# Forgetting attention: forget sums carried in the low queries' product, values high and low in one weight tile

## The chip, the cores and the metric

One core of one Trainium2 chip runs the whole program. The metric is the time of one execution on the device in microseconds (us), taken as the median of several runs. Smaller is better. TensorE (PE in the rows) does the matrix products and the transposes, VectorE (DVE), ScalarE (ACT) and GpSimd (POOL) the elementwise work, and SyncE (SP) issues the DMA transfers.

## What is computed

The program is two transformer blocks on 512 tokens of width 1024, all in f32. The part that the change touches is the second attention of the first block, with 8 heads of width 64, a forget gate per head, and causal softmax:

```python
log_f = log_sigmoid(f_logit + b_forget)            # (1, 512, 8)
F = cumsum(log_f, axis=1).transpose(0, 2, 1)       # forget sums of the 8 heads
z = einsum('bhtd,bhsd->bhts', q, k) * 64 ** -0.5
z = z + F[..., :, None] - F[..., None, :]
z = where(s <= t, z, -1e30)
y_b = einsum('bhts,bhsd->bhtd', softmax(z), v)
y_b = (y_b * silu(z_b)) @ w_o_fox
```

F of the query is the same for all keys of a row, so it drops out of the softmax. Only -F of the key has to be added to the scores.

## The kernel before

All products are made in fp32r from two parts: each f32 operand is split into a high part (rounded to fp32r) and a low part (the rest), and a product is high x high + high x low + low x high. Weights come in 201 "units" of 128x1024 through a ring of four tiles; for each, ScalarE rounds the high part (`refill` -> `hi`, tile wh) and GpSimd subtracts the low part (`low`, tile wl). The order of work is written out by hand: one program per engine, with signals (semaphores) between them. An engine does its own list strictly in order.

The second attention runs after the first one ("a") and is called "b". Its values are projected by `vproj("b", ...)` (TensorE) into banks 2 to 5; ScalarE copies each bank to VBh (`vproj` in its program), VectorE subtracts the low part into VBl (`v_low`). Between the four steps of that projection TensorE computes the forget sums (`forget`), and VectorE writes -F into the tile FT: rows 0 to 7 hold the high parts of the 8 heads, rows 64 to 71 the low parts.

Heads come in pairs c = 0 to 3, with x = 0 or 1 in the pair. For each head the tile Q2[p][x] holds the high queries twice (once in each half of the 128 partitions), K2[p][x] the high keys in the head's own half and the low keys in the other half, and QL0[p][x] the low queries in the own half and zeros in the other one. For each block i of 128 queries (i = 3, 2, 1, 0, with 512, 384, 256 and 128 keys) `qk_b` on TensorE issues three fp32r products and a bf16 mask into bank 2+i. The first gives high x high + high x low, the second low x high, and the third selects the head's row of FT by a one-hot column of the constants (72 rows of contraction):

```python
pe.mm(PS[b][:, 0:n], Q2[p][x][:, w], K2[p][x][:, 0:n], True, False)
pe.mm(PS[b][:, 0:n], QL0[p][x][:, w], K2[p][x][:, 0:n], False, False)
pe.mm(PS[b][:, 0:n], conr[0:72, CO + h:CO + h + 1].to_broadcast([72, 128]), FT[0:72, 0:n], False, False)
```

VectorE takes the row maxima (tile stat), ScalarE does exp and the division (tm<-ps,stat and tm<-tm,stat), TensorE transposes (`turn_b`), ScalarE and VectorE split the transposed probabilities into PTh and PTl, and `pv_b` multiplies with the values: for each of four key blocks j, with 512, 384, 256 and 128 queries, three products into bank 6+h%2. The weights are the 128 columns of a head *pair*, so of the 128 rows that come out only the 64 of the head are used. `gate_y` on VectorE multiplies these with silu(z) and every second head splits the result for the output projection.

For each head TensorE's list is `turn_b(h)`, then half a unit or a whole unit or two half units of projections, `qk_b(h+1)`, `pv_b(h)`, and more projections (of the gates, `gate`, and of the next pair's q, k and z, `beside_a` and `beside_b`). For the last pair (heads 6 and 7) only the gates' units 14 and 15 are left: between `turn_b(7)` and `pv_b(7)` TensorE has half a unit, 12 products of 512 columns. ScalarE's list for a head is `turn_b(h)` (the PTh copies), the high parts of q or k, `qk_b(h+1)` (exp and division), for odd h the silu of z, and `gate(h+8)` (the eviction ge<-ps and the refill of a wh tile). VectorE's is `turn_b(h)` (PTl), the low parts of q or k (`qk_low`), the maxima and reciprocals of head h+1, `gate_y(h)` and `gate_add(h)` (two steps of a matrix-vector product).

Of the kernel before, what the change touches and what calls it, by code (L numbers as in the profile page):

```python
# [43 lines left out]
def constants():  # L44

    i = np.arange(128)
    c = {
        "ident": np.eye(128),
        "tri8": np.where(i[:, None] >= i[None, :], -8.0, 0.0),
        "m8": np.full((128, 128), -8.0),  # L50
        "o1024": np.full((128, 128), 2.0 ** -10),
        "o128": np.full((128, 128), 2.0 ** -7),
        "o512": np.full((128, 128), 2.0 ** -9),
        "triu": np.where(i[:, None] <= i[None, :], 1.0, 0.0),
        "one": np.ones((128, 128)),
    }
    rot = np.zeros((128, 128))
    for g in (0, 64):
        for j in range(8):
            rot[g + 8 + j, g + j] = 1.0  # L60
            rot[g + j, g + 8 + j] = 1.0
    c["rot"] = rot
    out = np.zeros((128, NCON), np.float32)
    for n, name in enumerate(CONSTS):
        o = n * 128 + (16 if n >= N_R else 0)
        out[:, o:o + 128] = c[name]
    o = N_R * 128
    for h in range(8):
        out[h, o + h] = 1.0
        out[64 + h, o + h] = 1.0  # L70
# [174 lines left out]
def build(nc, args):  # L245
# [50 lines left out]
    VAh = at("vah", [P, 4, T], F32R)  # L296
    VAl = at("val", [P, 4, T], F32R)
    vb0 = off[0]
    VBh = at("vbh", [P, 4, T], F32R)
    VBl = at("vbl", [P, 4, T], F32R)  # L300
# [22 lines left out]
    SZ = [at(f"sz{i}", [P, T], F32) for i in range(2)]  # L323
    FT = at("ft", [P, T], F32R)
    MA = at("ma", [P, U], F32, a1)
# [73 lines left out]
    def sig(name, step=1):  # L399
# [28 lines left out]
        sig(n) for n in ("s_cum", "s_ew", "s_ewh", "s_ewl", "s_pv", "s_gy", "s_yh", "s_yl"))  # L428
    s_fz, s_fd, s_fa, s_fp = sig("s_fz"), sig("s_fd"), sig("s_fa"), sig("s_fp")
    s_bias, s_pe, s_rc, s_pn, s_dn = sig("s_bias"), sig("s_pe"), sig("s_rc"), sig("s_pn"), sig("s_dn")  # L430
    s_turn, s_pth, s_ptl = sig("s_turn"), sig("s_pth"), sig("s_ptl")
# [41 lines left out]

    eps = con_raw[:, 9:10]

    def mg(tiles, k):
# [3 lines left out]
    def tensor_program(pe):  # L480
# [278 lines left out]
        def qk_b(h):  # L759
            c, p, x = h // 2, (h // 2) % 2, h % 2  # L760
            pe.wait_ge(s_ql, "b", c, x)
            pe.wait_ge(s_kl, "b", c, x)
            pe.wait_ge(s_fd, "ft")
            for i in (3, 2, 1, 0):
                b, n, w = 2 + i, 128 * (i + 1), slice(i * 128, (i + 1) * 128)
                take(b)
                pe.mm(PS[b][:, 0:n], Q2[p][x][:, w], K2[p][x][:, 0:n], True, False)
                pe.mm(PS[b][:, 0:n], QL0[p][x][:, w], K2[p][x][:, 0:n], False, False)
                pe.mm(PS[b][:, 0:n], conr[0:72, CO + h:CO + h + 1].to_broadcast([72, 128]), FT[0:72, 0:n], False, False)
                mask(b, 128 * i, 256, "b", h, i)  # L770
                bank[b] = (s_pe, ("b", h, i))
# [13 lines left out]
        def pv_b(h):  # L785
            c, b = h // 2, 6 + h % 2
            take(b)
            for i in (3, 2, 1, 0):
                pe.wait_ge(s_ptl, "b", h, i)
            for j in range(4):  # L790
                vh, vl = (x[:, j, c * 128:(c + 1) * 128] for x in (VBh, VBl))
                pe.wait_ge(s_vl, "b", j)
                pe.mm(PS[b][:, 128 * j:T], vh, PTh[:, j, 128 * j:T], j == 0, False)
                pe.mm(PS[b][:, 128 * j:T], vh, PTl[:, j, 128 * j:T], False, False)
                last = pe.mm(PS[b][:, 128 * j:T], vl, PTh[:, j, 128 * j:T], False, j == 3)
            last.then_inc(*s_pv.up("b", h))
# [570 lines left out]
    def scalar_program(act):  # L1367
# [47 lines left out]
        def vproj(br, nm, dh):  # L1415
            for u in range(4):
                if u == 3:
                    for t in v_rows(br):
                        if br == "b":
                            act.wait_ge(l_mout[t // 2], 0)  # L1420
                        if t != v_rows(br)[3]:
# [3 lines left out]
                        if br == "d":  # L1425
                            act.wait_ge(s_root, "m2", "cols")
                            act.fn(dh[:, t, :], PS[2 + t][:, :], ACT.Copy,
                                   scale=sm[:, 64 + t:65 + t]).then_inc(*s_vh.up(br, t))
                        else:
                            act.fn(dh[:, t, :], PS[2 + t][:, :], ACT.Copy).then_inc(*s_vh.up(br, t))  # L1430
# [98 lines left out]

        vproj("b", "bv", VBh)  # L1530

# [15 lines left out]
        def turn_b(h):  # L1547
            for i in (3, 2, 1, 0):
                if h:
                    act.wait_ge(s_pv, "b", h - 1)  # L1550
                else:
# [4 lines left out]
                       ACT.Copy).then_inc(*s_pth.up("b", h, i))  # L1556

        qk_b(0)
        for h in range(8):
# [4 lines left out]
            if h < 7:  # L1564
                qk_b(h + 1)
            if c < 4 and not even:
                z_gate("b", c)
# [341 lines left out]
    def vector_program(dve):  # L1909
# [122 lines left out]
        def v_low(br, dh, dl):  # L2032
            for t in v_rows(br):
                dve.wait_ge(s_vh, br, t)
                if br == "d":
                    dve.stt(dl[:, t, :], PS[2 + t][:, :], sm[:, 64 + t:65 + t], f32(dh[:, t, :]), ALU.mult,
                            ALU.subtract).then_inc(*s_vl.up(br, t))
                else:
                    split_low(dl[:, t, :], PS[2 + t][:, :], dh[:, t, :], (br, t), s_vl)

        def qk_low(br, c, step, heads=(0, 1)):
            p = c % 2
            for x in heads:
                own, other = HALVES[x]
                if step == 1:
                    dve.wait_ge(s_fz, "low")
                    dve.wait_ge(s_qh, br, c, x)
                    dve.stt(QL0[p][x][own, :], PS[qkz_bank(br, c, "q")][own, :], q_scale(br), f32(Q2[p][x][own, :]),
                            ALU.mult, ALU.subtract).then_inc(*s_ql.up(br, c, x))
                if step == 3:  # L2050
                    dve.wait_ge(s_kh, br, c, x)
                    split_low(K2[p][x][other, :], PS[qkz_bank(br, c, "k")][own, :], K2[p][x][own, :], (br, c, x), s_kl)

        def gate_y(br, h, dh, dl):
            c, z = h // 2, SZ[(h // 2) % 2]
            r = 64 * (h % 2)
            dve.wait_ge(s_pv, br, h)
            dve.wait_ge(s_sz, br, c)
            dve.tt(z[r:r + 64, :], PS[6 + h % 2][r:r + 64, :], z[r:r + 64, :], ALU.mult).then_inc(*s_gy.up(br, h))
# [90 lines left out]
        dve.ts(f1, PS[1][0:8, :], -1.0, ALU.mult).then_inc(*s_fd.up("f"))  # L2150
        dve.wait_ge(s_fz, 0)
        dve.wait_ge(s_fd, "f")
        dve.cp(FT[0:8, :], f1).then_inc(*s_fd.up("fh"))
        dve.wait_ge(s_fd, "fh")
        dve.tt(f0, f1, f32(FT[0:8, :]), ALU.subtract).then_inc(*s_fd.up("fl"))
        dve.wait_ge(s_fd, "fl")
        dve.cp(FT[64:72, :], f0).then_inc(*s_fd.up("ft"))

# [33 lines left out]

        v_low("b", VBh, VBl)
        qk_b(0)
# [468 lines left out]
    def pool_program(pool):  # L2663
# [27 lines left out]
        for name in FIRST:  # L2691
            refill(name)
        pool.zero(f32(FT[:, :])).then_inc(*s_fz.up(0))
        for name in UNITS[N_ADA:PLACE["oa", 0]]:
            if name in FIRST:
                continue
            refill(name)
            for h in range(4):
# [261 lines left out]
```

## Time and profile before

| what | before |
|---|---|
| runs, median | 1287.35 us (1287.19 to 1292.65, 3 runs) |
| the profiled execution | 1286.98 us, of it span in the profile 1285.2 us |
| mean granted TensorE clock | 0.994 |
| TensorE matmuls / weight loads busy | 1252.1 us (97%) / 1044.3 us (81%) |
| VectorE, ScalarE, GpSimd busy | 761.0, 586.1, 746.4 us |
| chain that ended last | PE 68%, DVE 22%, ACT 5% |

The busy time of TensorE is modelled at the matmuls' ends, so two matmuls overlap in the rows; how far apart they *start* is what one costs. An engine that isn't on the chain costs nothing until somebody waits for it, and the span differs from the execution's time by 1.8 us at its edges.

### The profile page before, as it was taken

What the parts mean: (1) busy time and instruction counts of PE and PEld (TensorE: products, weight loads), DVE (VectorE), ACT (ScalarE), POOL (GpSimd) and SP (SyncE); (2) the same over time, 40 slices, a digit from 0 to 9 for tenths busy, and PEclk for the clock granted to TensorE, in tenths of its full rate; (3) what the DMA queues carried; (4) which work ended last, traced back from release to release, by engine and by line L of the source; (5) the groups of instructions that cost most, each with busy time, mean ns of one, the idle gap of its engine ahead of it and who ended that gap; (6) DMA issues with size and microseconds to landing.
All of it is one profiled execution on the core that took longest, in us unless ns stands there. A gap on an engine that the chain in (4) does not pass through costs nothing.

```text
span 1285.2 us, 17060 instructions
## 1 busy us (share of the span) xinstructions
PE 1252.1 (97%) x6226; PEld 1044.3 (81%) x6226; DVE 761.0 (59%) x1245; ACT 586.1 (46%) x956; POOL 746.4 (58%) x863
## 2 busy tenths in 40 slices
PE   5999999999999999999999999999999999999997
PEld 4877778888888888887778988888888888888887
DVE  5868788334444367698787437754367616651564
ACT  3375667455665446233456654434334313331341
POOL 2634443434333676685445878535659958885782
PEclk9999999999999999999999999999999999999998
DMA  9412224233334733233224444212323332333322
GB/s 380 175 66 79 94 82 140 83 98 99 107 126 135 243 124 99 82 99 103 68 68 154 142 149 131 82 50 66 98 66 98 116 102 95 98 99 99 99 82 66
DMA packets 43107, 142.74 MB, mean 111 GB/s; under 512 B 4880, under 2 KB 7440, under 8 KB 41872
## 3 DMA queue, kind: packets, MB, share of 16 engines
q1 hardware_dynamic: 42768, 141.39, 33.6%
q8 instruction: 50, 0.82, 0.3%
q10 hardware_dynamic: 256, 0.26, 0.1%
q14 instruction: 33, 0.27, 0.1%
HBM read 130.88 MB, written 8.39 MB: 108 GB/s over the span
## 4 chain that ended last, share of the span: by engine, by line
PE 68%; DVE 22%; ACT 5%; issue 3%; POOL 1%; DMA 1%; DVEq 0%; SPq 0%; ACTq 0%; POOLq 0%
PE ps L125 67%; DVE tm L138 5%; DVE ac L138 4%; ACT tm L132 3%; DVE tm L135 3%; DVE ma L138 1%; ACT L132 1%; PE ps L129 1%; DVE x L138 1%; DVE spl L135 1%; DVE tm L143 1%; DVE sph L146 1%; DVE ewl L135 1%; DVE zh L146 1%; DMA x<-xin 1%
## 5 line engine op out<-in xcount | busy, mean ns | idle before, releaser
L135 POOL TENSOR_TENSOR wl<-raw,wh 128x256 fp32r<-128x256 f32 x804 | 689.1, 890 | 479.8 <-ACT wh L132 471.9
L132 ACT ACTIVATE wh<-raw 128x1024 fp32r<-128x1024 f32 x201 | 212.1, 1056 | 308.2 <-PE ps L125 302.3
L125 PE MATMUL ps<-hh,wh 128*128 128x512 f32 x872 | 344.4, 395 | 0.3 <-DVE tm L138 0.3
L125 PE MATMUL ps<-hl,wh 128*128 128x512 f32 x872 | 340.8, 391 | 0.0
L125 PE MATMUL ps<-hh,wl 128*128 128x512 f32 x872 | 340.6, 391 | 0.0
L125 PEld LDWEIGHTS ps<-hh,wl 128*128 128x128 f32 x872 | 164.2, 188 | 34.7
L125 PEld LDWEIGHTS ps<-hh,wh 128*128 128x128 f32 x872 | 164.5, 189 | 33.9 <-DVE tm L138 0.8
L125 PEld LDWEIGHTS ps<-hl,wh 128*128 128x128 f32 x872 | 164.4, 189 | 33.0
L135 DVE TENSOR_TENSOR tm<-tm,tm 128x512 f32<-128x512 f32 (+4 forms) x113 | 94.1, 837 | 41.5 <-ACT tm L132 38.3
L138 DVE SCALAR_TENSOR_TENSOR tm<-cb,par_sb,tm 128x512 f32<-128x512 f32 x88 | 87.3, 992 | 50.5 <-ACT tm L132 47.1
L132 ACT ACTIVATE tm<-tm 128x512 f32<-128x512 f32 (+3 forms) x109 | 54.1, 531 | 81.0 <-DVE tm L138 65.0
L135 DVE TENSOR_TENSOR x<-ps,x 128x512 f32<-128x512 f32 (+1 forms) x44 | 28.0, 639 | 86.1 <-PE ps L125 83.7
L125 PE MATMUL ps<-zh,wh 128*128 128x512 f32 (+1 forms) x200 | 73.0, 365 | 0.3 <-DVE x L135 0.3
L125 PE MATMUL ps<-zl,wh 128*128 128x512 f32 (+1 forms) x200 | 72.8, 364 | 0.2 <-POOL zl L135 0.2
L125 PE MATMUL ps<-zh,wl 128*128 128x512 f32 (+1 forms) x200 | 72.7, 364 | 0.0
L132 ACT ACT_TABLE_LOAD x50 | 64.2, 1283 | 13.9 <-DVE stat L149 7.2
L138 DVE SCALAR_TENSOR_TENSOR ac<-cpf,par_sb,ac 128x512 f32<-128x512 f32 x60 | 59.6, 993 | 1.6
L132 ACT ACTIVATE tm<-ps,stat 128x256 f32<-128x256 f32 (+3 forms) x80 | 40.4, 515 | 34.9 <-DVE stat L149 34.8
L135 DVE TENSOR_TENSOR cb<-ps,rb 128x512 f32<-128x512 f32 x44 | 30.1, 684 | 28.6 <-PE ps L125 28.5
L132 ACT ACTIVATE tm<-cb,par_sb 128x512 f32<-128x512 f32 x44 | 31.3, 711 | 29.8 <-DVE cb L135 29.8
L125 PEld LDWEIGHTS ps<-zh,wh 128*128 128x128 f32 x200 | 37.7, 189 | 6.6 <-DVE x L135 0.7
L125 PEld LDWEIGHTS ps<-zl,wh 128*128 128x128 f32 x200 | 37.7, 189 | 6.5 <-POOL zl L135 0.6
(308 smaller groups left out, 2270.7 us busy)
## 6 DMA issues: line engine op xcount, KB each, us to landing
raw<-units SPq DMA_DIRECT2D x201, 512.0 KB, 3.5
ada<-units SPq DMA_DIRECT2D x16, 512.0 KB, 14.6
kept<-ge SPq DMA_DIRECT2D x16, 256.0 KB, 2.7
tm<-kept SPq DMA_DIRECT2D x16, 256.0 KB, 3.7
tm<-gate_w SPq DMA_DIRECT2D x12, 256.0 KB, 3.9
x<-xin SPq DMA_DIRECT2D x2, 1024.0 KB, 6.1
x<-xin SPq DMA_DIRECT2D x1, 2048.0 KB, 10.2
out<-x SPq DMA_DIRECT2D x16, 128.0 KB, 1.8
```

What stands on the lines that cost most here:

```text
L125: return self.none if self.e is None else self.e.matmul(out, lhs, rhs, start=start, stop=stop, skip_group_check=skip)
L129: return self.none if self.e is None else self.e.transpose(out, in_, ident)
L132: return self.none if self.e is None else self.e.activation(out, in_, func, **kw)
L135: return self.none if self.e is None else self.e.tensor_tensor(out, a, b, op)
L138: return self.none if self.e is None else self.e.scalar_tensor_tensor(out, a, s, b, op0, op1)
L143: return self.e.tensor_scalar(out, a, s1, s2, op0) if op1 is None else self.e.tensor_scalar(out, a, s1, s2, op0, op1)
L146: return self.none if self.e is None else self.e.tensor_copy(out, in_)
```

## The change

- **Scores.** The rows with the forget sums move into a copy of the keys, KF[x]: the own half holds the high keys (copied from K2 by the new `key_copy` on VectorE), the other half rows of -F: high parts in rows 0 to 7 of that half, low parts in rows 32 to 39. QL0's other half, zeros before, now holds the head's one-hot column, copied by VectorE in `qk_low`. So the second product gives low x high and -F together; the third one goes. There is one KF for each x, and it lies in the last quarters of VAh and VAl (the first attention's values). GpSimd zeroes the two ahead of the weight unit bv3, in place of one memset of FT at the start.
- **Values.** High and low values lie side by side, 64 and 64 columns for each head, in one tile VB. `pv_b` issues two products for each key block in place of three (both parts of the probabilities by the same 128 weights); rows 0 to 63 of the bank then hold what comes from the high values and rows 64 to 127 what comes from the low ones (low x low among them, which was left out before). ScalarE copies the lower half of the bank to the new tile FO (`low_half`), VectorE adds it in place in PSUM to the upper half, and then multiplies with silu(z) as before.
- **Order.** ScalarE's `low_half(h)` waits for `pv_b(h)` and stands behind exp and division of head h+1, ahead of the silu and of the gates' eviction. VectorE's addition stands in `gate_y(h)`.

The number of instructions changes by -64 on TensorE, +26 on VectorE, +8 on ScalarE, +1 on GpSimd. The diff's core:

```diff
+    KF = [at(f"kf{x}", [P, T], F32R, a1 + 4096 + 8192 * x + 6144) for x in range(2)]
+    VB = at("vb", [P, 4, 2 * T], F32R, vb0)
...
-    FT = at("ft", [P, T], F32R)
+    FO = at("fo", [64, T], F32)
...
             pe.wait_ge(s_fd, "ft")
+            pe.wait_ge(s_kf, c, x)
+            pe.wait_ge(s_hot, c, x)
             for i in (3, 2, 1, 0):
...
                 pe.mm(PS[b][:, 0:n], Q2[p][x][:, w], K2[p][x][:, 0:n], True, False)
-                pe.mm(PS[b][:, 0:n], QL0[p][x][:, w], K2[p][x][:, 0:n], False, False)
-                pe.mm(PS[b][:, 0:n], conr[0:72, CO + h:CO + h + 1].to_broadcast([72, 128]), FT[0:72, 0:n], False, False)
+                pe.mm(PS[b][:, 0:n], QL0[p][x][:, w], KF[x][:, 0:n], False, False)
...
             for j in range(4):
-                vh, vl = (x[:, j, c * 128:(c + 1) * 128] for x in (VBh, VBl))
+                both = VB[:, j, 128 * h:128 * h + 128]
                 pe.wait_ge(s_vl, "b", j)
-                pe.mm(PS[b][:, 128 * j:T], vh, PTh[:, j, 128 * j:T], j == 0, False)
-                pe.mm(PS[b][:, 128 * j:T], vh, PTl[:, j, 128 * j:T], False, False)
-                last = pe.mm(PS[b][:, 128 * j:T], vl, PTh[:, j, 128 * j:T], False, j == 3)
+                pe.mm(PS[b][:, 128 * j:T], both, PTh[:, j, 128 * j:T], j == 0, False)
+                last = pe.mm(PS[b][:, 128 * j:T], both, PTl[:, j, 128 * j:T], False, j == 3)
...
+        def low_half(h):
+            if h:
+                act.wait_ge(s_fold, h - 1)
+            act.wait_ge(s_pv, "b", h)
+            act.fn(FO[:, :], PS[6 + h % 2][64:128, :], ACT.Copy).then_inc(*s_half_out.up(h))
...
+        def key_copy(c, x):
+
+            own = HALVES[x][0]
+            dve.wait_ge(s_kh, "b", c, x)
+            if c:
+                dve.wait_ge(s_z, "b", 2 * c - 1, 0)
+            dve.cp(KF[x][own, :], K2[c % 2][x][own, :]).then_inc(*s_kf.up(c, x))
...
+                    if br == "b":
+                        h = 2 * c + x
+                        dve.cp(QL0[p][x][other, :],
+                               conr[other, CO + h:CO + h + 1].to_broadcast([64, T])).then_inc(*s_hot.up(c, x))
...
             dve.wait_ge(s_pv, br, h)
+            if br == "b":
+                dve.wait_ge(s_half_out, h)
+                o = PS[6 + h % 2]
+                dve.tt(o[r:r + 64, :], o[0:64, :], FO[:, :], ALU.add).then_inc(*s_fold.up(h))
+                dve.wait_ge(s_fold, h)
...
-        dve.cp(FT[0:8, :], f1).then_inc(*s_fd.up("fh"))
+        dve.cp(KF[1][0:8, :], f1).then_inc(*s_fd.up("fh"))
+        dve.cp(KF[0][64:72, :], f1).then_inc(*s_fd.up("fh0"))
...
-        dve.cp(FT[64:72, :], f0).then_inc(*s_fd.up("ft"))
+        dve.cp(KF[1][32:40, :], f0).then_inc(*s_fd.up("fl1"))
+        dve.cp(KF[0][96:104, :], f0).then_inc(*s_fd.up("ft"))
+        for x in range(2):
+            key_copy(0, x)
```

How the instructions stand now, at three places. TensorE, the last products of a head's values (head 6, key blocks 2 and 3) and the next projection; before:

```order
L125 MATMUL ps<-pth,vbh 128x256
L125 MATMUL ps<-ptl,vbh 128x256
L125 MATMUL ps<-pth,vbl 128x256
L125 MATMUL ps<-pth,vbh 128x128
L125 MATMUL ps<-ptl,vbh 128x128
L125 MATMUL ps<-pth,vbl 128x128
L125 MATMUL ps<-hh,wh_56 128x512
```

and in the change, from the last block's scores on (k and kf are the keys, q and ql the queries):

```order
L126 MATMUL ps<-k_11_116,q_11_120 128x128
L126 MATMUL ps<-kf_98,ql_11_124 128x128
L126 MATMUL ps<-mk 128x128
L126 MATMUL ps<-pth,vb 128x512
L126 MATMUL ps<-ptl,vb 128x512
L126 MATMUL ps<-pth,vb 128x384
L126 MATMUL ps<-ptl,vb 128x384
L126 MATMUL ps<-pth,vb 128x256
L126 MATMUL ps<-ptl,vb 128x256
L126 MATMUL ps<-pth,vb 128x128
L126 MATMUL ps<-ptl,vb 128x128
L126 MATMUL ps<-hh,wh_56 128x512
```

One product of three has gone from every block of the scores and of the values, and nothing else moved on TensorE.

VectorE, from the forget sums to head 0's maxima; before:

```order
L143 TENSOR_SCALAR tm_67<-ps 8x512
L146 CAST ft<-tm_67 8x512
L135 TENSOR_TENSOR tm_66<-tm_67,ft 8x512
L146 CAST ft<-tm_66 8x512
L135 TENSOR_TENSOR vbl<-ps,vbh 128x512 x4
L149 TENSOR_REDUCE stat<-ps 128x1 x4
```

and in the change:

```order
L144 TENSOR_SCALAR tm_67<-ps 8x512
L147 CAST kf_98<-tm_67 8x512
L147 CAST kf_97<-tm_67 8x512
L136 TENSOR_TENSOR tm_66<-tm_67,kf_98 8x512
L147 CAST kf_98<-tm_66 8x512
L147 CAST kf_97<-tm_66 8x512
L147 COPY kf_97<-k_00_113 64x512
L147 COPY kf_98<-k_01_114 64x512
L136 TENSOR_TENSOR vb<-ps,vb 128x8x64 x4
L150 TENSOR_REDUCE stat<-ps 128x1 x4
```

Four copies have come in ahead of the four low parts of the values, which free the banks of head 0's scores.

VectorE, from head 6's `gate_y` to head 7's PTl (sz is the silu tile, ma the gate vector); before:

```order
L135 TENSOR_TENSOR sz_126<-ps,sz_126 64x512
L138 SCALAR_TENSOR_TENSOR ma<-tm_70,par_sb,ma 128x512
L138 SCALAR_TENSOR_TENSOR ma<-tm_71,par_sb,ma 128x512
L135 TENSOR_TENSOR ptl<-ps,pth 128x4x128
L135 TENSOR_TENSOR ptl<-ps,pth 128x3x128
```

and in the change:

```order
L136 TENSOR_TENSOR ps<-ps,fo 64x512
L136 TENSOR_TENSOR sz_129<-ps,sz_129 64x512
L139 SCALAR_TENSOR_TENSOR ma<-tm_70,par_sb,ma 128x512
L139 SCALAR_TENSOR_TENSOR ma<-tm_71,par_sb,ma 128x512
L136 TENSOR_TENSOR ptl<-ps,pth 128x4x128
L136 TENSOR_TENSOR ptl<-ps,pth 128x3x128
```

The addition stands ahead of three others that head 7's PTl has to wait behind, and it waits itself for ScalarE's copy, which stands here:

```order
L133 ACTIVATE tm_69<-tm_69,stat 128x128
L133 ACTIVATE fo<-ps 64x512
L133 ACTIVATE ge_87<-ps,par_sb 128x512
L133 ACTIVATE wh_56<-raw_52 128x1024
L133 ACTIVATE pth<-ps 128x4x128
```

That is ScalarE in the change, between head 7's division and head 7's PTh; without the fo row the list is the one of before.

## Rows read from the trace of the kernel before

**Rows 1.** The page: busy time of each engine.
```profile
PE 1252.1 (97%) x6226; PEld 1044.3 (81%) x6226; DVE 761.0 (59%) x1245; ACT 586.1 (46%) x956; POOL 746.4 (58%) x863
```
**Rows 2.** Stretches of the span: us; busy of PE, PEld, DVE, ACT, POOL; clock, DMA share, GB/s.
```profile
276.00:412.00 136.00, 135.83 (x711) 113.44 (x710) 60.53 (x140) 85.73 (x181) 47.98 (x68) 1.00 0.33 111
412.00:640.00 228.00, 227.42 (x1062) 186.34 (x1061) 157.84 (x225) 92.54 (x140) 147.42 (x165) 1.00 0.37 118
```
**Rows 3.** TensorE's waits in the stretch 300 to 500 us: total, times, longest.
```profile
PE ps L125 <- DVE ptl L135: 0.2, 1, 0.2
```
**Rows 4.** Timeline of TensorE, head 7's scores, then head 6's values: start us, duration us.
```profile
397.35 0.40 PE L125 MATMUL ps<-ft,conr 72*128 72x512 f32 x1
397.60 0.23 PE L125 MATMUL ps<-mk 128*128 128x128 bf16 x1
...
398.07 0.34 PE L125 MATMUL ps<-ft,conr 72*128 72x384 f32 x1
398.26 0.23 PE L125 MATMUL ps<-mk 128*128 128x128 bf16 x1
...
398.62 0.28 PE L125 MATMUL ps<-ft,conr 72*128 72x256 f32 x1
398.74 0.23 PE L125 MATMUL ps<-mk 128*128 128x128 bf16 x1
...
399.04 0.27 PE L125 MATMUL ps<-ft,conr 72*128 72x128 f32 x1
399.15 0.23 PE L125 MATMUL ps<-mk 128*128 128x128 bf16 x1
...
399.74 0.40 PE L125 MATMUL ps<-pth,vbl 128*128 128x512 f32 x1
399.98 0.33 PE L125 MATMUL ps<-pth,vbh 128*128 128x384 f32 x1
```
**Rows 5.** Timelines of VectorE, ScalarE, TensorE: forget sums, values' split, head 0's last scores.
```profile
270.77 0.68 DVE L143 TENSOR_SCALAR tm<-ps 8x512 f32<-8x512 f32 x1 [7.79 <-PE ps L125]
273.28 0.42 DVE L146 CAST ft<-tm 8x512 fp32r<-8x512 f32 x1
277.09 0.69 DVE L135 TENSOR_TENSOR vbl<-ps,vbh 128x512 fp32r<-128x512 f32 x1 [0.60 <-ACT vbh L132]
...
276.46 0.60 ACT L132 ACTIVATE vbh<-ps 128x512 fp32r<-128x512 f32 x1 [0.70 <-PE ps L125]
...
278.14 0.31 PE L125 MATMUL ps<-k,q 128*128 128x128 f32 x1
```
**Rows 6.** Pieces of the chain of waits at head 7: start us, us, what.
```profile
404.14 0.45 ACT ge L132
...
405.68 0.60 ACT pth L132
...
406.30 1.70 DVE ptl L135 x4
...
408.13 11.89 PE ps L125 x63
```
**Rows 7.** Timelines of TensorE, ScalarE and VectorE, heads 6 and 7.
```profile
403.94 1.25 PE L129 MATMUL ps<-con_raw,tm 128*128 128x128 f32 x10
...
400.62 1.92 ACT L132 ACTIVATE tm<-tm,stat 128x512 f32<-128x512 f32 x4
...
401.34 0.68 DVE L135 TENSOR_TENSOR sz<-ps,sz 64x512 f32<-64x512 f32 x1 [0.41 <-PE ps L125]
401.95 1.40 DVE L138 SCALAR_TENSOR_TENSOR ma<-tm,par_sb,ma 128x512 f32<-128x512 f32 x2
```
**Rows 8.** Timelines of ScalarE, VectorE, TensorE: copies between halves, and the pair c = 1.
```profile
286.05 2.42 ACT L132 ACTIVATE q<-ps 64x512 fp32r<-64x512 f32 x4
...
302.43 1.41 DVE L135 TENSOR_TENSOR k<-ps,k 64x512 fp32r<-64x512 f32 x2 [1.67 <-ACT k L132]
319.16 1.69 DVE L135 TENSOR_TENSOR ptl<-ps,pth 128x512 fp32r<-128x512 f32 x4 [7.18 <-ACT pth L132]
...
304.32 0.39 PE L125 MATMUL ps<-k,q 128*128 128x512 f32 x1
```

More of the change, by code:

```diff
@@ L69, in constants @@
         out[h, o + h] = 1.0
-        out[64 + h, o + h] = 1.0
+        for r in (32, 64, 96):
+            out[r + h, o + h] = 1.0
     inv = np.power(np.float32(500000.0), -(np.arange(0, 16, 2, dtype=np.float32) / np.float32(16)))
@@ L429, in build @@
     s_fz, s_fd, s_fa, s_fp = sig("s_fz"), sig("s_fd"), sig("s_fa"), sig("s_fp")
+    s_hot, s_kf, s_half_out, s_fold = sig("s_hot"), sig("s_kf"), sig("s_half_out"), sig("s_fold")
     s_bias, s_pe, s_rc, s_pn, s_dn = sig("s_bias"), sig("s_pe"), sig("s_rc"), sig("s_pn"), sig("s_dn")
@@ L474, in build, with heads, per_head @@
     eps = con_raw[:, 9:10]
+    def heads(tile, t, part):
+        return tile[:, t, :].rearrange("p (h x d) -> p h x d", h=8, x=2)[:, :, part, :]
+    def per_head(bank):
+        return bank[:, :].rearrange("p (h d) -> p h d", h=8)
     def mg(tiles, k):
@@ L785, in pv_b @@
         def pv_b(h):
-            c, b = h // 2, 6 + h % 2
+            b = 6 + h % 2
             take(b)
@@ L1419, in vproj @@
                         if br == "b":
-                            act.wait_ge(l_mout[t // 2], 0)
+                            act.wait_ge(l_mout[0], 0)
+                            act.wait_ge(l_mout[1], 0)
                         if t != v_rows(br)[3]:
@@ L1428, in vproj @@
                                    scale=sm[:, 64 + t:65 + t]).then_inc(*s_vh.up(br, t))
+                        elif br == "b":
+                            act.fn(heads(VB, t, 0), per_head(PS[2 + t]), ACT.Copy).then_inc(*s_vh.up(br, t))
                         else:
@@ L1527, in scalar_program @@
         act.fn(TM[0][0:8, :], TM[0][0:8, :], ACT.Ln, bias=1.0).then_inc(*s_fa.up("ln"))
-        vproj("b", "bv", VBh)
+        vproj("b", "bv", None)
         def qk_b(h):
@@ L1565, in scalar_program @@
                 qk_b(h + 1)
+            low_half(h)
             if c < 4 and not even:
@@ L2037, in v_low @@
                             ALU.subtract).then_inc(*s_vl.up(br, t))
+                elif br == "b":
+                    split_low(heads(VB, t, 1), per_head(PS[2 + t]), heads(VB, t, 0), (br, t), s_vl)
                 else:
                     split_low(dl[:, t, :], PS[2 + t][:, :], dh[:, t, :], (br, t), s_vl)
+        def key_copy(c, x):
[4 more added lines that the diff above has]
+            dve.cp(KF[x][own, :], K2[c % 2][x][own, :]).then_inc(*s_kf.up(c, x))
         def qk_low(br, c, step, heads=(0, 1)):
@@ L2052, in qk_low @@
                     split_low(K2[p][x][other, :], PS[qkz_bank(br, c, "k")][own, :], K2[p][x][own, :], (br, c, x), s_kl)
+                    if br == "b" and c:
+                        key_copy(c, x)
         def gate_y(br, h, dh, dl):
@@ L2150, in vector_program @@
         dve.ts(f1, PS[1][0:8, :], -1.0, ALU.mult).then_inc(*s_fd.up("f"))
-        dve.wait_ge(s_fz, 0)
+        dve.wait_ge(s_fz, "keys")
         dve.wait_ge(s_fd, "f")
-        dve.cp(FT[0:8, :], f1).then_inc(*s_fd.up("fh"))
+        dve.cp(KF[1][0:8, :], f1).then_inc(*s_fd.up("fh"))
+        dve.cp(KF[0][64:72, :], f1).then_inc(*s_fd.up("fh0"))
         dve.wait_ge(s_fd, "fh")
-        dve.tt(f0, f1, f32(FT[0:8, :]), ALU.subtract).then_inc(*s_fd.up("fl"))
+        dve.tt(f0, f1, f32(KF[1][0:8, :]), ALU.subtract).then_inc(*s_fd.up("fl"))
         dve.wait_ge(s_fd, "fl")
-        dve.cp(FT[64:72, :], f0).then_inc(*s_fd.up("ft"))
+        dve.cp(KF[1][32:40, :], f0).then_inc(*s_fd.up("fl1"))
+        dve.cp(KF[0][96:104, :], f0).then_inc(*s_fd.up("ft"))
+        for x in range(2):
+            key_copy(0, x)
         def top(key, k, b, n):
@@ L2191, in gate_add @@
                     dve.stt(o, t[:, :], pcol("c", k), o, ALU.mult, ALU.add).then_inc(*s_mod.up(*key))
-        v_low("b", VBh, VBl)
+        v_low("b", None, None)
         qk_b(0)
@@ L2692, in pool_program @@
             refill(name)
-        pool.zero(f32(FT[:, :])).then_inc(*s_fz.up(0))
         for name in UNITS[N_ADA:PLACE["oa", 0]]:
@@ L2696, in pool_program @@
                 continue
+            if name == ("f", 0):
+                pool.wait_ge(s_pv, "a", 7)
+                for x in range(2):
+                    last = pool.zero(f32(KF[x][:, :]))
+                last.then_inc(*s_fz.up("keys"))
             refill(name)
```

## The prediction, made before the changed kernel ran

> **What bounds the kernel now.** I read the page's busy times first: TensorE is busy for 1252.1 of 1285.2 us, and no other engine for more than 761.0 us [rows 1]. That average says where to look, not what the edit is worth, so I cut the span into stretches. In 276 to 412 us, where the second attention runs, TensorE is busy for 135.83 of 136.00 us with the clock granted at 1.00 (its upper level, 2.4 GHz), while VectorE has work for 60.53 us and ScalarE for 85.73 us [rows 2]. The waits of TensorE say the same: between 300 and 500 us it waits once, for 0.2 us [rows 3]. So in this stretch a matmul that goes shortens the kernel by the distance between its start and the next one's, until some other engine comes too late. The stretch behind it, 412 to 640 us, is bound in the same way (227.42 of 228.00 us, [rows 2]), with 0.37 of the DMA time used, and its weights are fetched when TensorE frees a ring tile. So what is won here is not given back there.
>
> **What goes from TensorE.** The durations in the timeline overlap; the cost is start to start. The forget product of head 7 with 512 columns starts at 397.35 and the mask behind it at 397.60: 0.25 us. With 384, 256 and 128 columns it is 0.19, 0.12 and 0.11 us [rows 4]. That is 0.67 us a head; the other heads' rows read 0.66. The third product of the values costs 0.24 us at 512 columns [rows 4], and I take the same 0.19, 0.12 and 0.11 for its shorter ones, less a hundredth or two as read: 0.64. Sum: 8 heads x (0.66 + 0.64) = 10.4 us for 64 matmuls. Both bounds are near: a reading error of 0.01 us in each of 64 is 0.6 us.
>
> There is a rule of the Trainium skill that speaks against this price. The page "TensorE: Matmul & The Clock Gate", section "Back-to-back issue gap", gives sustained spacings of about 81 ns at 128 columns and 131 ns at 512. With a straight line between them the four widths make 0.42 us, the 64 products 6.8 us, and the sum below would come to a gain of about 5.8 us in place of 9.4. The trace disagrees: 512 columns take 0.25 us here, so the sum goes by the rows.
>
> **What comes in on VectorE.** 26 instructions, eight heads: 8 one-hot copies and 8 key copies of 64x512, 8 additions of 64x512 out of PSUM, 2 more small casts. For the additions the nearest row is the product with silu, also 64x512 with one operand in PSUM: 0.68 us [rows 7]. For a copy of 512 columns the trace has the cast at 0.42 us [rows 5]; the upper bound is a two-operand instruction of the same width, 0.68 us. I take 0.43 us for key copies, and think the one-hot copy, whose source is one column repeated, may be up to 0.68. Together some 13 us on an engine with 75 us to spare in this stretch; what counts is where each stands.
>
> *One-hot copies* (in `qk_low`): behind the low queries, ahead of the maxima of the next head. They push these by 0.5 to 1.2 us, but TensorE has a whole unit or more of projections (5.5 us) between those scores' values and the transposes that need the division. Cost 0; with that cover gone up to 1.2 us each time. For pair 0 they fall into the first attention's last head.
>
> *Key copies of the pairs 1 to 3*: VectorE splits both heads' keys from 302.43 for 1.41 us, and TensorE starts the scores at 304.32 [rows 8]. Now one copy is between the two: the first head's low keys and its copy end at 302.43 + 0.7 + 0.45 = 303.6 us. TensorE needs only these. 0.7 us are left, so 0; at the bound of 0.68 for the copy it is still in time.
>
> *Key copies and forget rows of pair 0.* VectorE starts on the forget sums at 270.77 and writes the last row of FT from 273.28 to 273.70 [rows 5]. Four more copies of 0.43 us would be 1.7 us; part of the old chain was slow (1.1 us for a subtraction on 8 rows) beside GpSimd's work, so I put the values' split at 275.2 instead of 273.7. Four times 0.69 us, back to back, end at 277.95. The last one can't start before ScalarE's copy ends at 276.46 + 0.60 anyway, and ended at 277.78 before. TensorE wants that bank for head 0's last scores at 278.14 - 0.55 (three forget products gone by then) = 277.6 us. So it waits about 0.4 us where it waited for nothing. Bounds: 0.2 us if the chain stays as it was, 1.0 us with 0.68 for each copy. I take 0.4. The split itself now writes runs of 64 columns; PTl, also split into pieces, keeps the pace of a plain tile (1.69 us for 1280 columns, [rows 8]), so no charge for that.
>
> **What comes in on ScalarE.** Eight copies of 64x512 from one half of the partitions to the other. The high queries are such copies: four in 2.42 us, 0.6 us each [rows 8]. In the middle heads ScalarE is early for everything behind them: the silu and the gates' eviction move by up to 1.3 us, and the refilled weight tile is needed three units later. 0. GpSimd's two memsets stand in a gap of its queue: 0.
>
> **Where the two meet: head 7.** This is the one place where the chain already leaves TensorE: gates' eviction at 404.14, PTh at 405.68, PTl 406.30 to 408.00, values at 408.13 [rows 6]. There is only half a unit between the transposes (403.94, [rows 7]) and the values. Now, in the old times less what TensorE has won since head 7's scores: head 6's values end 1.3 us earlier, the transposes start at 402.64. ScalarE's division starts 0.24 us earlier than 400.62 and ends at 402.30 [rows 7]. The copy FO takes it to 402.9, the very moment the gates' product is done: the eviction isn't late by this, and PTh would come 1.3 us earlier as all else. But VectorE can't begin head 6's addition before 402.9. Addition 0.68, product 0.68, two steps of the gate vector 1.40 [rows 7]: it is free at 405.7, and PTl could have begun at 405.0. It ends at 407.3, the values start at 407.4; TensorE would be ready at 406.5. It waits 0.9 us where it waited some 0.3: cost 0.6 us. Bounds: 0 if the addition overlaps better, 1.5 if the copy or the addition takes 0.5 us more. I take 0.6.
>
> After head 7 the addition delays the gate vector by 1.4 us more; TensorE wants it only behind half a unit and a whole one (8.2 us), against about 5 us of VectorE's list. 0.
>
> **Sum.** -10.4 + 0.4 + 0.6 = -9.4 us against the profiled execution's 1286.98 us: 1277.6. The median of the runs was 0.37 us above that execution, so 1278.0 us, 0.73% less. Within 0.5% (6.4 us) a measurement of this kernel can't tell a change from none.
>
> **The rivals.**
> - *More of it is late than I found* (14%). If copies cost the bound of 0.68 us and ScalarE's copy holds the eviction, head 0 loses 1.0, head 7 1.5, and three places more 0.65 each (the pairs' key copies): 4.5 us in all, gain 10.4 - 4.5 = 5.9, time 1287.35 - 5.9 = 1281.5. For it: heads 0 and 7 have almost no slack. Against: in the middle heads VectorE stands idle for 7.18 us ahead of PTl [rows 8].
> - *The matmuls are worth less than their spacing* (5%). If TensorE's pace is set by the pairs of weight load and product around them, neighbours could stretch, and each would bring only the shortest spacing seen, 0.11 us [rows 4]: 64 x 0.11 - 1.0 = 6.0 us, 1281.4. This is close to what the page's rule gave. Against: forget products of 512 columns stand 0.25 us from the next, not 0.11.
> - *Slower than before* (3%). One mechanism: the copy and the in-place addition of each head stand ahead of the next PTl in VectorE's list, and `pv_b` waits for PTl. By rows the two take 1.3 us. Let them take y more: head 7, without slack, loses y, and the six heads before it lose what of y goes beyond VectorE's 7.2 us of idle time ahead of PTl [rows 8]. y + 6 (y - 7.2) = 9.4 gives y = 7.5: beyond that the gain is gone. At y = 8.5 the loss is 8.5 + 7.8 = 16.3 us, the time 1278.0 + 16.3 = 1294.3. It would need an in-place write to PSUM that behaves like nothing in the trace.
> - *It doesn't do what it says*: no chance left for that. TensorE's list has 64 products fewer, all of them forget products and third products of the values, and nothing else has moved on it.
>
> **How the numbers follow.** The forecast has 78%, and the time is its: 1278.0. The rivals that end within 0.5% have 19% but reach across the line at 1280.9, and 3% are slower. A part of the first rival is still faster: 0.80 faster, 0.17 the same, 0.03 slower. Range: low end 1275.8 = no added wait, the old 0.3 us at head 7 gone and 0.6 us of reading error the other way (1286.98 - 10.4 - 0.3 - 0.6 = 1275.7, rounded up); high end 1282.0, the first rival with half a us for the runs' spread.
>
> **What would show it.** In the changed profile, 276 to 412 us should end near 402.5: the stretch between the start of head 1's scores and that of head 7's should be 6 x 1.3 = 7.8 us shorter, with no waits of TensorE between. The matmul count should fall by 64. TensorE should have a wait of about 0.4 us at head 0's last scores (for VectorE's vb) and one of 0.5 to 0.9 at head 7's values (for ptl). fo<-ps should last 0.6 us and ps<-ps,fo 0.7. The forecast is wrong if waits for kf, ptl or vb add up to over 3 us, if the spacing of the products that are left has grown, or if a later stage shows new waits of more than 1 us.

## The result, and the profile after

| what | before | changed |
|---|---|---|
| runs beside each other, median | 1287.51 us (1287.19 to 1292.65, 4) | 1277.74 us (1277.17 to 1278.74, 4) |
| ratio, 95% interval | | 0.9906 [0.9888, 0.9924] |
| profiled execution, span | 1286.98, 1285.2 us | 1277.17, 1275.4 us |

The changed kernel is faster. Its median was forecast at 1278.0 us and is 1277.74. The ratio is not that of the two medians, which is 0.9924, the upper end of its interval. Two later comparisons of the same kernel gave 0.9929 [0.9909, 0.9948] and 0.9919 [0.9901, 0.9937].

The page's busy times, to be read beside [rows 1]: 64 matmuls fewer, 26 instructions more on VectorE, 8 more on ScalarE, and TensorE bounds the span as before.

```profile
PE 1239.7 (97%) x6162; PEld 1032.8 (81%) x6162; DVE 776.0 (61%) x1271; ACT 590.5 (46%) x964; POOL 753.3 (59%) x864
```

The stretches that answer to [rows 2] (us; busy of PE, PEld, DVE, ACT, POOL; clock, DMA share, GB/s):

```profile
276.00:402.50 126.50, 125.66 (x646) 103.77 (x645) 73.13 (x159) 90.45 (x189) 53.27 (x68) 1.00 0.36 116
402.50:630.50 228.00, 227.58 (x1062) 186.36 (x1061) 158.76 (x227) 92.52 (x140) 148.78 (x165) 1.00 0.37 119
```

TensorE's waits from 300 to 500 us, for [rows 3] (total, times, longest):

```profile
PE ps L126 <- DVE ptl L136: 0.8, 1, 0.8
PE ps L126 <- DVE tm L136: 0.2, 1, 0.2
```

One wait grew, from 0.2 to 0.8 us, the one before head 7's values. VectorE has 12.6 us more to do in the attention, and TensorE notices 0.6 us of it there. The wait for tm is new and stands behind the attention, at 495.6 us (it is taken up below, under "Behind the attention").

**Start to start.** The timeline of TensorE at head 7's scores, the place of [rows 4] (start us, duration us):

```profile
389.02 0.39 PE L126 MATMUL ps<-k,q 128*128 128x512 f32 x1
389.25 0.39 PE L126 MATMUL ps<-kf,ql 128*128 128x512 f32 x1
389.48 0.23 PE L126 MATMUL ps<-mk 128*128 128x128 bf16 x1
389.52 0.42 PE L126 MATMUL ps<-k,q 128*128 128x384 f32 x1
...
390.62 0.23 PE L126 MATMUL ps<-mk 128*128 128x128 bf16 x1
390.66 0.48 PE L126 MATMUL ps<-pth,vb 128*128 128x512 f32 x1
```

A row of scores is now two products and the mask, and the products that are left kept their distance: 0.23 us at 512 columns. To see what that is worth, take the first projection product behind the values of each head in both traces:

| behind the values of head | before, us | changed, us | difference | gain of this head |
|---|---|---|---|---|
| 2 | 327.62 | 323.62 | -4.00 | |
| 3 | 346.68 | 341.38 | -5.30 | 1.30 |
| 4 | 365.74 | 359.15 | -6.59 | 1.29 |
| 5 | 384.80 | 376.92 | -7.88 | 1.29 |
| 6 | 401.14 | 391.96 | -9.18 | 1.30 |

**Head 0.** The timeline of VectorE from the forget sums to head 0's first maxima, for [rows 5] (start us, us; in brackets the idle time ahead and what ended it):

```profile
270.82 0.68 DVE L144 TENSOR_SCALAR tm<-ps 8x512 f32<-8x512 f32 x1 [7.79 <-PE ps L126]
271.60 1.43 DVE L147 CAST kf<-tm 8x512 fp32r<-8x512 f32 x2
273.06 0.68 DVE L136 TENSOR_TENSOR tm<-tm,kf 8x512 f32<-8x512 f32 x1
273.77 0.87 DVE L147 CAST kf<-tm 8x512 fp32r<-8x512 f32 x2
274.67 0.87 DVE L147 CAST kf<-k 64x512 fp32r<-64x512 f32 x2
275.58 2.48 DVE L136 TENSOR_TENSOR vb<-ps,vb 128x512 fp32r<-128x512 f32 x4
277.98 1.14 DVE L150 TENSOR_REDUCE stat<-ps 128x1 f32<-128x512 f32 x2
```

The timeline of TensorE at head 0's scores:

```profile
276.41 0.47 PE L126 MATMUL ps<-k,q 128*128 128x512 f32 x1
...
277.86 0.23 PE L126 MATMUL ps<-mk 128*128 128x128 bf16 x1
278.11 0.33 PE L126 MATMUL ps<-k,q 128*128 128x128 f32 x1
...
278.43 0.48 PE L126 MATMUL ps<-hh,wh 128*128 128x512 f32 x1
```

The bank of the last scores is the last that the values' split frees, and they start at 278.11, where they started at 278.14 before. The whole row of scores lasts 2.02 us (276.41 to 278.43), not 2.29 us (276.26 to 278.55) less the 0.65 us of the missing products: 0.38 us are lost here, 0.2 us of it directly ahead of the last block. The row also starts 0.15 us later; 0.05 us of that was there already when the forget sums began (270.82 against 270.77).

**Head 7.** Pieces of the chain of waits, for [rows 6] (start us, us, what):

```profile
394.44 0.60 ACT fo L133
...
395.14 0.70 DVE ps L136
...
396.47 1.40 DVE ma L139 x2
397.87 1.60 DVE ptl L136 x4
...
399.61 2.44 PE ps L126 x12
```

ScalarE's copy (fo), the addition in PSUM (ps), the product with silu, the gate vector (ma), PTl, then the values: the order in which the prediction told it. From the transposes' start to the values' start it took 4.19 us before [rows 6, 7] and takes 4.84 now (394.77 to 399.61): 0.65 us lost. The fo copies last 596 ns and the additions 696 ns on the mean of eight.

**Behind the attention.** Two of VectorE's products for the next stage, whose columns TensorE sums, took longer in the change. First before, then in the change (start us, us):

```profile
503.46 1.82 DVE L135 TENSOR_TENSOR tm<-tm,tm 128x512 f32<-128x512 f32 x2
...
494.33 2.40 DVE L136 TENSOR_TENSOR tm<-tm,tm 128x512 f32<-128x512 f32 x2
```

TensorE waits for them and loses 0.6 us. All 13 traces of a kernel with the change, whole or in part, have 2.39 or 2.40 us here, and the one trace of before has 1.82. Why they take longer was not tried. From 590 us on 1.2 us are won in pieces of 0.1 to 0.5 us, at places whose instructions are the same in both kernels.

### The profile page after: what moved, and what is told of

Same layout as the page of the kernel before. It is cut to its first block, busy times and chain, and to the rows that moved or that the text cites. A ratio compares the mean times of both kernels' runs of the same rounds, so it can differ in the third digit from the quotient of the medians.

```text
span 1275.4 us, 16982 instructions
## 1 busy us (share of the span) xinstructions
PE 1239.7 (97%) x6162; PEld 1032.8 (81%) x6162; DVE 776.0 (61%) x1271; ACT 590.5 (46%) x964; POOL 753.3 (59%) x864
## 4 chain that ended last, share of the span: by engine, by line
PE 70%; DVE 20%; ACT 6%; issue 3%; POOL 1%; DMA 1%; DVEq 0%; SPq 0%; ACTq 0%; POOLq 0%
PE ps L126 69%; DVE tm L139 5%; ACT tm L133 3%; DVE tm L136 3%; DVE ma L139 1%; DVE ac L139 1%; ACT L133 1%; PE ps L130 1%; DVE spl L136 1%; DVE sph L147 1%; DVE tm L144 1%; DVE x L139 1%; DVE ewl L136 1%; DVE zh L147 1%; DMA x<-xin 1%
```

## The experiments

Offsets below are differences between the start times of the same product in two traces, counted from the last projection ahead of head 0's scores if nothing else is said. Each kernel with a number in the heading differs from the changed kernel by the edit shown.

**1. The changed kernel again.** No edit.

> The changed kernel, unaltered, once more: how much of its time is scatter. By the rows compared so far the attention's stretch explains 9.2 us of 9.8 us between the two profiles; the other 0.6 us was lost and won behind 500 us, at waits that the change doesn't touch. Theory A (those 0.6 us are scatter of single executions): the median lies 9.2 to 9.8 us below the kernel before, the waits behind 500 us differ between this profile and the first one of the same kernel by a few tenths of a us. Theory B (a real gain of about 12 us, the ratio 0.9906 of the first comparison): the median lies 11 to 13 us below.

Measured: 1281.26 us (1277.77 to 1282.84, 6 runs), ratio 0.9929 [0.9909, 0.9948]; span of the profile 1275.9. The two traces agree to 0.1 us through the attention. So the attention's gain repeats, and the single executions differ by up to 5 us for another reason. Their mean granted clocks point to it: the three executions at 0.995 and 0.996 took 1277.77 to 1279.91 us, the three at 0.991 and 0.992 took 1282.61 to 1282.84 us (last section).

**2. Scores alone.** The forget sums stay in the low queries' product; values and output are as before.

```diff
         def pv_b(h):
-                both = VB[:, j, 128 * h:128 * h + 128]
+                vh, vl = (x[:, j, c * 128:(c + 1) * 128] for x in (VBh, VBl))
...
-                last = pe.mm(PS[b][:, 128 * j:T], both, PTl[:, j, 128 * j:T], False, j == 3)
+                pe.mm(PS[b][:, 128 * j:T], vh, PTl[:, j, 128 * j:T], False, False)
+                last = pe.mm(PS[b][:, 128 * j:T], vl, PTh[:, j, 128 * j:T], False, j == 3)
```

> The change's first part alone: forget sums in the low queries' product, values as before. Theory (a removed matmul is worth the distance between starts, 0.65 us a head): -5.2 us, with about 0.5 us of new wait of TensorE around head 0's scores, so -4.7 us against before, 1282.7; no more wait at head 7 than before (0.2 us). Rival (matmuls are worth only the shortest spacing, 0.11 us): 32 x 0.11 - 0.5 = -3.0 us.

Measured: 1284.31 us (12 runs), 0.9966 [0.9952, 0.9981]. By 399 us it has won 4.7 us, as expected, and not the rival's 3.0.

**3. Values alone.** The reverse: forget products as before, values in one tile, copy and addition as in the change (against the kernel before: VB, `low_half`, the addition; `qk_b` untouched).

> The change's second part alone: high and low values in one weight tile, copy and addition of the halves; forget sums by their own product as before. (FO lies in the last quarter of VAh here.) Theory: -5.2 us for 32 matmuls, +0.6 us at head 7, where the copy and the addition stand ahead of PTl, nothing at head 0: -4.6 us, 1282.8, with a wait of TensorE for ptl of 0.8 us at head 7. Rival (shortest spacing): 32 x 0.11 - 0.6 = -2.9 us. If both parts come out as by the theory, their sum is -9.3 us, that of the whole change.

Measured: 1285.93 us (12 runs), 0.9974 [0.9961, 0.9987]. That is 3.4 us less than before by the ratio, nearer to the rival's 2.9 than to the 4.6 expected, so the total doesn't decide between them; the stretch does. By 410 us the trace has won 4.7 us. Then 2.2 us are lost at 504 to 510 us: 0.6 of it stands in every trace with the change ("Behind the attention"), the other 1.6 in a stretch whose products are 0.43 us apart. The parts add up, 4.7 + 4.7 = 9.4 us against 9.2 together, and neither pays alone what both pay together: each alone has a wait for PTl of 0.2 or 0.4 us (0.8 was expected here), where the whole has 0.8.

**4. ScalarE's copy behind the gates' evictions.**

```diff
-            low_half(h)
             if c < 4 and not even:
                 z_gate("b", c)
             gate(h + 8)
+            low_half(h)
```

> The changed kernel with one line moved: on ScalarE the copy of the bank's half stands behind the silu and the gates' eviction and its refill, not ahead of them. Theory (at head 7 VectorE's addition waits for the copy, and PTl behind it): the copy of head 6 comes 1.5 us later (0.6 eviction, 0.95 refill), so TensorE's wait for ptl grows from 0.8 to 2.3 us; head 7's own copy stands behind gate unit 15 and pushes the gate vector, for which TensorE then waits another 0.5 to 1 us: +2 to +2.5 us against the changed kernel. Middle heads: no wait. Rival (the place of the copy is of no consequence, as in the middle heads): 0.

Measured: 1301.48 us (1298.04 to 1302.86), 1.0087 [1.0068, 1.0105]: slower than before. It is 20 us above the changed kernel in the runs beside each other and 22.5 us above it in the profiles, where 2 to 2.5 were expected. The expectation was wrong by far. TensorE's waits from 300 to 500 us:

```profile
PE ps L126 <- DVE ptl L136: 9.3, 4, 3.7
PE ps L126 <- DVE ma L139: 1.5, 1, 1.5
```

The chain of waits at one of the four:

```profile
314.24 0.02 ACT ge L133
...
314.82 1.05 ACT wh L133
...
315.89 0.60 ACT fo L133
...
316.59 0.71 DVE ps L136
...
317.32 0.70 DVE sz L136
...
319.54 1.40 DVE ma L139 x2
...
320.98 0.70 DVE ptl L136
```

The eviction ge waits for the gates' whole product, which at heads 1, 3 and 5 ends some 8.4 us behind the values (314.2 against 305.8). So the copy stands behind TensorE itself, and everything of VectorE's behind the copy. It comes 7.3 us later than in the changed kernel there (315.89 against 308.60 at head 1) and 1.5 us later at the even heads (295.73 against 294.26 at head 0). What then waits at 321.81 is not the values but head 3's *scores*: they go to the banks that PTl(2) still reads. The same happens at the scores of heads 5 and 7; the fourth wait is at head 7's values. So PTl(h) has an earlier deadline than the prediction gave it, `qk_b(h+1)` and not `pv_b(h)`. In the changed kernel that costs nothing: there PTl(2) ends at 318.1 us. How far the clock has a part in the rest of the loss is told in the last section.

**5. The copy late for head 6 alone**, to price one such place.

> The changed kernel with the half-bank copy behind gate eviction and refill for head 6 alone. The run with all heads' copies late showed head 6's and 7's own places spoilt by waits and a halved clock before them; here nothing goes before. Theory: the copy starts at 396.6 instead of 394.4, the addition, the product and the gate vector behind it end at 400.0 instead of 397.8, PTl by 401.7 instead of 399.5: TensorE's wait for ptl grows by 2.2 us, to 3.0. If the clock is still halved after a wait of that size, the products behind it stand 0.43 us apart in place of 0.23 for some us, and the total is 3.5 us or more; if 2.2 us, a wait of this size costs only itself.

Measured: 1285.71 us (8 runs), 0.9957 [0.9941, 0.9973]. The one wait:

```profile
PE ps L126 <- DVE ptl L136: 3.5, 1, 3.5
```

3.5 against 0.8 us: +2.76 at head 7's values (expected 2.2). But by 409 us it is +5.6. The stretch behind the wait:

```profile
402.30:409.20 6.90, 6.83 (x20) 5.78 (x21) 3.36 (x6) 0.59 (x1) 0.00 (x0) 0.55 0.37 134
```

TensorE was busy all the time and did 20 matmuls, with the clock granted at 0.55 on the mean.

**6. Head 7, VectorE's part.** Head 6's addition, silu product and gate vector go behind PTl(7).

```diff
                 qk_b(h + 1)
+            if h == 6:
+                continue
+            if h == 7:
+                gate_y("b", 6, VAh, VAl)
+                gate_add(6)
             gate_y("b", h, VAh, VAl)
```

> The changed kernel with head 6's gate_y and gate_add behind head 7's PTl on VectorE. In the changed kernel's profile PTh's first piece ends at 397.2 and PTl starts at 397.8, pushed by addition, product and gate vector. Theory: PTl starts 0.6 us earlier, TensorE's wait for ptl falls from 0.8 to 0.2 us, the whole by 0.6 us; in the profile head 7's values start 0.6 us earlier against the start of its transposes (4.84 us in the changed kernel, 4.2 here). That is less than the median of a few runs can show. Rival (the wait was ScalarE's, with PTh behind eviction and refill): no change of the 4.84 us.

Measured: 1279.30 us (6 runs), 0.9911 [0.9891, 0.9931]; head 7's values are 0.60 us nearer to its transposes, and the wait is 0.3. The theory holds: VectorE's list ahead of PTl(7) is what TensorE waited for.

**7. Head 7, ScalarE too.** As 6, and the refill of the weight tile (1.05 us, 395.65) goes behind PTh(7).

> As e2_head7_dve, and on ScalarE the refill of the weight tile (0.95 us) moved from between gate unit 14's eviction and head 7's PTh to behind this PTh. Theory: PTh and PTl another 0.95 us earlier, so TensorE's wait for ptl at head 7 is gone, 1.2 us less than the changed kernel in that place (values 3.65 us behind the transposes' start). Rival: the refilled weight is late for a later unit and TensorE waits there for wh.

Measured: 1279.63 us (6 runs), 0.9915 [0.9894, 0.9936]; the wait for ptl is gone, head 7's values are 1.0 us nearer (1.2 was expected), and the rival's wait for wh doesn't appear anywhere in the trace. VectorE's timeline, where PTl now comes first:

```profile
396.49 1.68 DVE L136 TENSOR_TENSOR ptl<-ps,pth 128x512 fp32r<-128x512 f32 x4 [3.46 <-ACT pth L133]
398.21 0.69 DVE L136 TENSOR_TENSOR ps<-ps,fo 64x512 f32<-64x512 f32 x1
```

It ends at 398.17, and TensorE takes up the values at 398.85 straight behind its projections. A repeat on another chip gave 0.9922 [0.9904, 0.9940] and again 1.0 us.

**8. No copy, no addition.** The low values' share of the result is left out.

> The changed kernel without ScalarE's copy and VectorE's addition; the low values' share of the result is left out. Theory: in heads 0 to 5 both are hidden, so the distance between the heads' transposes doesn't change; at head 7 TensorE's wait for ptl falls from 0.8 to about 0.2 us: 0.6 us in all. Rival (the two cost something in every head, by pushing the maxima or the gates' eviction): more than 1 us, spread over the heads.

Measured: 1278.17 us (6 runs), 0.9913 [0.9893, 0.9933]. Heads 0 to 6 are as in the changed kernel, and the wait at head 7 is back at its old size:

```profile
PE ps L126 <- DVE ptl L136: 0.2, 1, 0.2
```

By head 7's values the trace is 0.7 us ahead of the changed kernel's. So 16 new instructions of VectorE and ScalarE cost 0.6 to 0.7 us in all, and that at head 7.

**9. A version with what was learnt**, as 7, and at head 0 the key copy and forget rows that only head 1 needs go behind the values' split.

```diff
-        for x in range(2):
-            key_copy(0, x)
+        key_copy(0, 0)
...
         qk_b(0)
+        key_copy(0, 1)
```

> As e2_head7_both, and at head 0 everything that only KF[1] needs (low forget row, key copy) behind what KF[0] and the values' banks need. Theory: of the 0.5 us that TensorE lost around head 0's scores 0.2 to 0.3 us come back (the last bank is held by ScalarE's copy until 277.1 whatever VectorE does); with head 7's 1.2 us the attention's stretch is 1.4 us shorter than in the changed kernel, which would be 1276.4 us where that one has 1277.8. Rival (scatter of TensorE's clock decides): the median lies anywhere within 2.5 us of the changed kernel's, though the stretch is shorter by 1.4.

Measured: 1280.06 us (1278.01 to 1281.30, 6 runs), 0.9915 [0.9898, 0.9933]. Head 0 gave 0.2 us (0.2 to 0.3 was expected), and by 400 us the trace is 1.3 us ahead of the changed kernel's. Because the total didn't show it, it was run again beside the changed kernel, the expectations being:

> The version with head 7's and head 0's edits, again. Theory: 1.3 us less than the changed kernel up to 410 us, the median 1 to 1.5 us below it. Rival: no difference that can be told, since one halved-clock stretch more or less is worth as much.

> The version with both edits at head 7, again. Theory: the stretch from head 7's transposes to its values is 1.0 us shorter than in the changed kernel, the median 1 us below it if scatter allows (5 rounds don't resolve less than about 2 us). Rival: no difference that can be told.

> The changed kernel a third time, beside the two below on the same chip. So far its ratios were 0.9906 and 0.9929. Theory A (9.2 us by the stretch, the rest scatter of a halved TensorE clock that falls at places which differ between executions): ratio 0.991 to 0.994; the profile has stretches with products 0.43 us apart at 100 us and perhaps at 500 or 680 us, each worth 1.3 to 2 us. Theory B (12 us): 0.9906 or less.

Measured: version 9 1277.99 us (4 runs), 0.9901 [0.9883, 0.9920]; version 7 1280.69 (5 runs), 0.9922 [0.9904, 0.9940]; the changed kernel 1280.53 (5 runs), 0.9919 [0.9901, 0.9937]. In the traces version 9 is 1.3 us ahead at 400 us once more. In whole runs the intervals overlap: that version 9 is better than the changed kernel is shown for the stretch and stays open for the total. Both beat the kernel before.

## Where the prediction was right, and which step failed

- **What goes from TensorE, 10.4 us.** This was right. Each middle head is 1.30 us shorter, where 0.66 + 0.64 was forecast. The rule of the Trainium skill ("TensorE: Matmul & The Clock Gate", "Back-to-back issue gap") would have made it 6.8 us for the 64 products, 0.85 a head. Here the trace differs: 1.30, as start to start in the rows of before had it. The rival in which matmuls are worth less than their spacing falls with it.
- **VectorE's copies and additions.** Key and one-hot copies took 0.42 us in the median of each eight, so the guess that a one-hot copy may take up to 0.68 was too high; a few beside other work took 0.8 to 1.0. The additions took 0.70, as forecast. Zero cost in the middle heads was right: TensorE has no wait there.
- **Head 0, 0.4 us.** Measured were 0.38 us over the row of scores, with vb as the tile waited for, and 0.1 us at its start: 0.5. The split began at 275.58, not 275.2.
- **Head 7, 0.6 us.** Measured were 0.65, by the mechanism told, and runs 6 to 8 confirm each link: VectorE's list 0.6, ScalarE's refill 0.4, and without copy and addition the old wait of 0.2 us. (The prediction took the old wait as 0.3; its own rows say 0.2.) The addition of head 6 began at 395.14, and the values followed 4.5 us later, as worked out (402.9 to 407.4).
- **Sum.** The attention is 9.2 us shorter, where 9.4 was forecast. The span is 9.8 us shorter, so 0.6 us net were won behind it. What is won in the attention is not given back behind it, the prediction said; at 495 us 0.6 us of it is, and 1.2 us more are won from 590 us on. The prediction had neither.
- **The step that failed: the bounds of the range.** The low end of 1275.8 us allows for a wait less and 0.6 us of reading error, and for nothing else; only the high end has "half a us for the runs' spread". The median of 1277.74 lies inside the range; the ratio of 0.9906, put on the 1287.35 us of before, gives 1275.2 us, below the low end. So the term for the spread of the runs was missing below. The 0.37 us by which the median was put above the profiled execution had the same fault: in run 1 it lies 3.5 us above.
- **What the runs show in its place.** Three comparisons of the same kernel give 0.9906, 0.9929 and 0.9919; on 1287.35 us that is 1275.2, 1278.2 and 1276.9 us. Each interval reaches 2.3 to 2.5 us to either side, more than the 2.2 us between forecast and low end. Single executions of the changed kernel took 1277.17 to 1282.84 us, those of the kernel before 1286.74 to 1294.72. The mechanism held, and the sum did within 0.4 us. That the time by the ratio fell below the range in the first comparison and inside it in the other two is chance as far as is known: the attention gained the same 9.2 us in all three traces.
- **What was right for an incomplete reason.** The cover of PTl was measured to the head's own values. Run 4 shows that the next head's scores come first. The slower rival had the right chain (copy, addition, PTl), but by its formula a copy 7.3 us late at three heads and 1.5 us late at the others would cost about 1.8 us (three times 0.1 beyond the idle 7.2, and 1.5 at head 7, an estimate from the rows). Measured were 20: the deadline is nearer, and the price is not linear. The expectation of run 4 made the same error, four waits for PTl being priced as one.

## What to carry to other kernels

On a TensorE-bound stretch, price a matmul that goes at its start-to-start distance in the kernel's own rows. For what comes in on other engines, look first at the places with the shortest stretch of projections between producer and consumer. For a tile that is evicted, the deadline is the next writer of its bank as well as the next reader of its result. When the expected difference is 1 us in 1280, compare stretches of traces and not totals, and take the bounds of a forecast of the total from the spread of single executions.

## What was not expected of the hardware

**The granted clock falls in mid-work, in other places from run to run.** The changed kernel's first trace and a later one of the same program, same stretch of 3.6 us. First trace:

```profile
497.90:501.50 3.60, 3.60 (x25) 3.21 (x24) 0.30 (x2) 0.30 (x1) 1.25 (x2) 1.00 0.33 98
```

Later trace:

```profile
497.90:501.50 3.60, 3.60 (x14) 2.86 (x13) 0.00 (x0) 0.00 (x0) 0.84 (x2) 0.57 0.34 118
```

The products in the later one:

```profile
497.61 0.61 PE L126 MATMUL ps<-hl,wh 128*128 128x512 f32 x1
498.02 0.63 PE L126 MATMUL ps<-hh,wl 128*128 128x512 f32 x1
498.44 0.63 PE L126 MATMUL ps<-hh,wh 128*128 128x512 f32 x1
```

They stand 0.43 us apart, 0.23 at the upper level: the lower level, 1.2 GHz, against 2.4. What TensorE did ahead of it is the same in both traces: projections at 0.23 us, a gap of about 0.3 us, sixteen products of one column in 2.1 us. The stretch costs 1.5 us. Others stood at 33, 49, 104 and 680 us, in some traces and not in others, each costing 0.9 to 1.6 us where it stands. Not all of it stays: in the trace of run 6 what was lost at 33 and 49 us was made up by 54 us, and of the 1.4 us at 104 in the first trace 1.0 was made up by 276 us. The later trace, whose span is 3.3 us longer, has the ones at 498 and 680 us, 1.5 us each, and lacks the one at 104. So the two levels go a long way to explain why totals of one program differ by several us while its traces agree to 0.1 us in the attention. What decides whether the clock falls was not tried.

The Trainium skill ("TensorE: Matmul & The Clock Gate", "What's actually happening") says that how many products run slow can differ from run to run of one kernel. It tells this of a kernel's start; the rows here show it in mid-work as well.

**Behind the waits of over 3 us it fell each time.** Windows behind the four waits of run 4 (1.04, 1.03, 3.75 and 3.52 us), in order:

```profile
321.80:328.60 6.80, 6.79 (x37) 5.59 (x38) 5.72 (x15) 6.10 (x14) 3.02 (x4) 1.00 0.35 96
358.60:365.40 6.80, 6.78 (x37) 5.59 (x38) 5.73 (x15) 6.11 (x14) 3.01 (x4) 1.00 0.32 96
395.40:402.20 6.80, 6.77 (x26) 5.47 (x27) 3.30 (x11) 4.03 (x12) 0.00 (x0) 0.61 0.45 157
411.00:418.00 7.00, 6.83 (x26) 5.92 (x27) 0.02 (x1) 1.09 (x2) 0.00 (x0) 0.77 0.39 132
```

The mean clock was 1.00 behind the waits of 1 us, 0.61 and 0.77 behind the long ones, and 0.55 in run 5. That cost 2.5 and 1.4 us here and 2.8 us there, on top of the waits themselves. The length of the wait alone doesn't decide it, though. Behind the wait of 1.5 us for ma in run 4 the clock was at its lower level too:

```profile
426.40:431.40 5.00, 5.00 (x14) 3.94 (x14) 0.17 (x1) 0.00 (x0) 0.00 (x0) 0.50 0.96 334
```

And a wait of 1.7 us for atl, at 678 us, was followed by the stretch at 680 us in the later trace of the changed kernel and by none in the first. Three long waits are few, and that each fall had its cause in the wait was not tested by itself.

Of run 4's 22.5 us, 13 are there by the end of head 7's values, 4.9 come directly behind them (1.5 of it the wait for ma, most of the rest products at the lower level), and 4.8 at 498 to 504 us of the changed kernel's time, again with products 0.43 us apart. What the last has to do with the late copies is not shown.
